# A two-layer hybrid decoder step on eight cores: Winograd-form SwiGLU units that keep partial sums in PSUM, and a different order of loading

## Chip, cores and metric

The kernel runs on the 8 NeuronCores of one Trainium2 chip. Every core works on its own 1,024 prompt tokens (plus 2 neighbours and 16 sample tokens, padded to TH = 1,044 columns) with all the weights; nothing passes between cores. The metric is the device time of one execution in microseconds (us), that of the slowest core. Engines: PE (TensorE, with PEld for its weight loads), DVE (VectorE), ACT (ScalarE), POOL (GpSimd) and SP (the sync engine, which issues DMAs).

## The reference, cut to what matters

```python
h = x
for i in range(2):
    h = h + 0.5 * swiglu(rmsnorm(h, g1[i]), w_gate, w_up, w_down)     # ffn1: D 2048 -> 5632 -> 2048
    a = rmsnorm(h, g2[i])
    h = h + (gmlp(a) if i == 0 else short_conv(a))                    # a mixer, ends in a 2048x2048 projection
    h = h + 0.5 * swiglu(rmsnorm(h, g3[i]), w_gate, w_up, w_down)     # ffn2
    h = h + sigmoid(rmsnorm(h, g4[i]) @ w_ple_gate) * (p[i] @ w_ple_proj)
y = rmsnorm(h, g_fin)
# swiglu(x) = (silu(x @ w_gate) * (x @ w_up)) @ w_down ;  rmsnorm(x, g) = x * rsqrt(mean(x*x) + 1e-6) * g
```

All seven norms need the mean of squares over the 2,048 channels of every token before anything that is scaled by it can leave PSUM.

## The kernel before, in words

The residual `h` stays in SBUF, transposed: 16 chunks of 128 channels by 1,044 tokens in f32. Stages follow each other: ffn1, gMLP mixer, ffn2, PLE (the gated embedding) for layer 0; ffn1, short convolution, ffn2, PLE for layer 1; then the last norm and the stores.

An **FFN** (`ffn`, four times) is cut into five pieces of the 44 blocks of 128 hidden channels (8, 8, 8, 10, 10). A piece is 4 or 5 pairs of a gate unit and an up unit, then 8 down units, which add the piece's share to `h`. A **unit** (`unit`) multiplies a 2x2 block of matrices with seven products (Winograd's form of Strassen) instead of eight: `product(L[n], R[n], slot, nk, start)` issues nk x 2 matmuls of 261 columns into one of four PSUM slots of two banks. nk is 8 for gate and up units, 4 or 5 for down units ("nk=4", "nk=5"). The order on PE in a steady unit is 1, 5, then product 4 of the unit before (`prev`), 6, 2, 3, 7. Products 1 and 6 grow in slot X, 5 and 3 in Y, 2 in W; 7 and 4 go to X again. ACT copies X after product 1 (buffer t1), Y after 5 (t5) and X after 6 (tU) into SBUF; DVE adds them back when a quarter of the result is done (`evac`, quarter 0 after product 2, 1 after 3, 3 after 7, 2 after 4). A down quarter takes two DVE operations: PSUM + t into t, then t + h into h (quarter 2 takes one). The weights of the next unit need four f16 sums or differences (`prep_weights`), which DVE does all at once between quarter 0 and quarter 1. The first down unit of a piece (`joint`) first runs `prev`, then products 1, 5, 2 without the last k, then with it.

The **norm** sums are made on PE: `norm_sq` squares a finished chunk of h (ACT, f16), `norm_mm` multiplies it by a matrix of ones into banks 6 and 7 (S0, S1), one pair of 512-column matmuls per chunk; `norm_finish` ends it with the last 20 columns, a square root on ACT and a reciprocal on DVE into `rstdF`; `cap` (POOL) makes the bounded scale `sF` for the next FFN's operands, so that these (`make_xt`, eight DVE operations per pair of chunks) can be made while h is finished. In the last piece of an FFN `norm_mm` needs S0 and S1, so `take` leaves slot 3 out (`mode3`) and three slots remain.

**Order** is that of the code: every engine runs its instructions in the order in which the program emits them, and `Sync` puts in a semaphore wait wherever an operand isn't ready. Weights come by DMAs that POOL's queue issues (`wissue`, converting f32 to f16 or bf16), two units ahead, into three buffers; inputs come by SP's queue. At the start three weight blocks are issued, then the sixteen chunks of x on SP; all sixteen must be there before `sF` is known and the first `make_xt` can run. `ple` and `out_proj` are plain loops over 16 output chunks with 48 matmuls of 348 columns each and a `norm_mm` of the chunk before.

## Time and profile before

| | us |
|---|---|
| runs of the kernel | 5914.86, 5426.52, 5427.72; median 5427.72 |
| profiled execution | 5414.32 |
| its span on the slowest core (core 3) | 5413.3 |
| spans of the eight cores | 5399.7 to 5413.3 |
| mean granted TensorE clock of the cores | 0.966 to 0.969 |

The span is the time between the first and the last instruction of a core; 1.0 us lies around it. The profiled execution is 13.4 us under the median. A busy share counts the time in which an engine has an instruction in flight; matmuls overlap, so PE's share is not the share of its peak.

### The profile page before, as it was taken

The numbers are of one execution on the slowest core, as the hardware profiler recorded it, in microseconds if no ns is written. First come the engines' busy times: TensorE is split into PE (matmuls) and PEld (weight loads), VectorE is DVE, ScalarE is ACT, GpSimd is POOL, SyncE is SP. The second block draws the span as 40 slices with busy tenths as digits, with TensorE's granted clock in tenths as the row PEclk, the third lists the DMA queues.
The fourth block names the chain that finished last, engine by engine and source line by source line (L and its number), as shares of the span: only waits on it lengthen the run. The fifth ranks groups of instructions, "written<-read, shape, count | busy, mean of one in ns | idle before, by whom it ended". The sixth has DMA issues, their size and how long they took to land.

```text
span 5413.3 us, 93678 instructions; the slowest of 8 cores (5399.7 to 5413.3 us)
## 1 busy us (share of the span) xinstructions
PE 4700.5 (87%) x37432; PEld 3654.8 (68%) x37432; DVE 3337.6 (62%) x5675; ACT 1157.1 (21%) x1891; POOL 531.0 (10%) x597
## 2 busy tenths in 40 slices
PE   2998899786998998997888899987999898899875
PEld 0777778654667777785567778775666777787643
DVE  4677766526357677665577777664444677776545
ACT  1222222323112222223222222222001222222222
POOL 2000000120100000002200000002111000000122
PEclk9999999987999999999999999999999999999988
DMA  3344444262753343342644445434777344344345
GB/s 89 65 81 75 71 72 86 48 63 29 70 75 69 69 83 71 71 87 36 64 77 71 71 67 88 74 67 50 75 75 75 67 80 71 67 80 77 60 49 99
DMA packets 362893, 380.60 MB, mean 70 GB/s; under 512 B 314064, under 2 KB 314704, under 8 KB 339920
## 3 DMA queue, kind: packets, MB, share of 16 engines
q0 software_dynamic: 354592, 355.52, 44.7%
q1 hardware_dynamic: 7872, 19.08, 1.1%
q8 instruction: 303, 4.96, 0.4%
q14 instruction: 126, 1.03, 0.1%
HBM read 721.22 MB, written 8.96 MB: 135 GB/s over the span
## 4 chain that ended last, share of the span: by engine, by line
PE 59%; DVE 23%; issue 12%; ACT 3%; DMA 2%; DVEq 1%; POOL 1%; SPq 0%; ACTq 0%; POOLq 0%
PE ps L545 39%; PE ps L400 18%; DVE tb_v L308 9%; DVE nw_v L308 7%; ACT tb_v L320 2%; DVE h_v L308 1%; PE ps L433 1%; DVE rstdF_v L496 1%; DMA h_v<-xin 1%; DVE sig_v L308 1%; DVEq L115 1%; DVE buf_v L312 1%; DVE st_v L829 0%; DVE yo_v L312 0%; DVE hop_v L308 0%
## 5 line engine op out<-in xcount | busy, mean ns | idle before, releaser
L545 PE MATMUL ps<-xop_v,raw_v 128*128 128x261 f16 x11264 | 1401.2, 279 | 108.6 <-DVE tb_v L308 56.5
L545 PEld LDWEIGHTS ps<-xop_v,raw_v 128*128 128x128 f16 x11264 | 1108.0, 99 | 324.4 <-issue 134.7
L308 DVE TENSOR_TENSOR tb_v<-ps,tb_v 128x522 f32<-128x522 f32 x1008 | 702.6, 697 | 767.2 <-PE ps L545 718.0
L545 PE MATMUL ps<-xop_v,nw_v 128*128 128x261 f16 x8448 | 1053.1, 277 | 57.4 <-ACT tb_v L320 38.8
L320 ACT ACTIVATE tb_v<-ps 128x522 f32<-128x522 f32 x1008 | 597.2, 603 | 2072.6 <-PE ps L545 2064.4
L545 PEld LDWEIGHTS ps<-xop_v,nw_v 128*128 128x128 f16 x8448 | 823.7, 98 | 216.8 <-issue 80.4
L545 PE MATMUL ps<-hop_v,raw_v 128*128 128x261 f16 x5632 | 736.6, 278 | 165.8 <-DVE tb_v L308 165.8
L400 PE MATMUL ps<-xn_v,wsl_v 128*128 128x348 bf16 x5376 | 824.5, 315 | 44.2 <-DVE sig_v L308 22.2
L400 PEld LDWEIGHTS ps<-xn_v,wsl_v 128*128 128x128 bf16 x5376 | 525.1, 98 | 342.3 <-issue 56.2
L545 PEld LDWEIGHTS ps<-hop_v,raw_v 128*128 128x128 f16 x5632 | 548.7, 99 | 299.4 <-issue 200.3
L545 PE MATMUL ps<-hop_v,nw_v 128*128 128x261 f16 x4224 | 572.2, 280 | 9.7 <-ACT tb_v L320 7.9
L545 PEld LDWEIGHTS ps<-hop_v,nw_v 128*128 128x128 f16 x4224 | 418.3, 99 | 98.7 <-issue 23.2
L320 ACT ACTIVATE tb_v<-tb_v 128x522 f32<-128x522 f32 x352 | 225.0, 639 | 746.4 <-DVE tb_v L308 746.3
L308 DVE TENSOR_TENSOR h_v<-tb_v,h_v 128x522 f32<-128x522 f32 x480 | 337.2, 703 | 51.4 <-DVE tb_v L308 1.8
L308 DVE TENSOR_TENSOR h_v<-ps,h_v 128x522 f32<-128x522 f32 (+1 forms) x256 | 159.2, 632 | 338.7 <-PE ps L545 196.4
L320 ACT ACTIVATE sqt_v<-h_v 128x1024 f16<-128x1024 f32 x136 | 143.7, 1057 | 933.6 <-DVE h_v L308 925.5
L312 DVE SCALAR_TENSOR_TENSOR sgr_v<-tb_v,rstdF_v 128x522 f16<-128x522 f32 x352 | 245.6, 698 | 94.8 <-ACT tb_v L320 94.6
L433 PE MATMUL ps<-sqt_v,ones_h_v 128*128 128x512 f16 x288 | 99.3, 431 | 189.6 <-ACT sq_v L320 136.2
L400 PE MATMUL ps<-buf_v,wsl_v 128*128 128x348 bf16 x1536 | 237.0, 313 | 8.5 <-DVE buf_v L308 8.5
L371 POOL DMA_DIRECT2D raw_v<-ffn_d x160 | 85.7, 536 | 1407.7 <-PE ps L545 1407.7
L308 DVE TENSOR_TENSOR nw_v<-nw_v,raw_v 128x1024 f16<-128x1024 f16 (+2 forms) x336 | 195.8, 583 | 35.8 <-DVE nw_v L308 0.9
L400 PEld LDWEIGHTS ps<-buf_v,wsl_v 128*128 128x128 bf16 x1536 | 150.1, 98 | 94.7 <-issue 9.2
(111 smaller groups left out, 2740.0 us busy)
## 6 DMA issues: line engine op xcount, KB each, us to landing
raw_v<-ffn_g POOLq DMA_DIRECT2D x88, 1024.0 KB, 9.7
raw_v<-ffn_u POOLq DMA_DIRECT2D x88, 1024.0 KB, 9.4
raw_v<-ffn_d POOLq DMA_DIRECT2D x96, 512.0 KB, 5.3
raw_v<-ffn_d POOLq DMA_DIRECT2D x64, 640.0 KB, 6.8
wsl_v<-c_w_in POOLq DMA_DIRECT2D x48, 512.0 KB, 6.8
wsl_v<-a_w_in POOLq DMA_DIRECT2D x32, 512.0 KB, 7.0
wsl_v<-ple_w_gate POOLq DMA_DIRECT2D x32, 512.0 KB, 7.2
h_v<-xin SPq DMA_DIRECT2D x16, 522.0 KB, 4.3
```

Source lines behind the costliest of these rows:

```text
L115: self.engs[eng].wait_ge(self.sems[k], v)
L308: S.op(eng, [a, b], [out], lambda: e.tensor_tensor(out=out, in0=a, in1=b, op=op))
L312: S.op(eng, [a, b, *more], [out], lambda: e.scalar_tensor_tensor(out=out, in0=a, scalar=scalar, in1=b, op0=op0, op1=op1))
L320: S.op("act", [a, *more], [out], lambda: nc.scalar.activation(out=out, in_=a, func=func, **kw))
L371: S.dma("pool", [], [dst], key, lambda: nc.gpsimd.dma_start(out=dst, in_=src))
L400: last = nc.tensor.matmul(ps[:, pset[ti], 0:tn], lhsT=ws[:, k, :], rhs=rhs[:, k, t0:t0 + tn], start=(k == 0), stop=(k == nk - 1))
L433: S.op("pe", [sq[:, t0:t0 + 512], ones_h[:]], [bank(b)], lambda b=b, t0=t0: nc.tensor.matmul(bank(b), lhsT=ones_h[:], rhs=sq[:, t0:t0 + 51 ...
L496: S.op("dve", [dst[:]], [rstdF[:]], lambda: nc.vector.reciprocal(out=rstdF[:], in_=dst[:]))
L545: last = nc.tensor.matmul(ps[:, 2 * s + a, 0:NS], lhsT=lhs[:, k, :], rhs=rhs[:, k, a * NS:(a + 1) * NS], start=(start and k == 0), stop=(k ...
```

## The change

- **Unit.** In a steady unit ACT copies product 1 from slot X to slot W, PSUM to PSUM; product 2 accumulates on it (`start` False). t1 is no longer needed there, and quarter 0 is evacuated by one DVE operation. All three slots are taken at the unit's start. In down units t5 is added to h by POOL and tU (and t1 in `joint` units) by DVE as soon as they are copied (`early_down`), and every quarter is then one DVE addition of PSUM into h. The four weight sums are spread: one after quarter 0, one after quarter 1, two after quarter 3. In `joint` units `prev` runs between the first parts of products 5 and 2.
- **Norms.** In the FFNs, in `out_proj` and in the last `ple`, the squares are added up in SBUF by DVE (`acc_pair`, `acc_sq`), and three f32 matmuls with a matrix of 1/2048 sum them over the partitions at the end. `norm_mm` remains at the start and in the first `ple`. All four slots serve the last piece. 1/sqrt is made by Ln and Exp on ACT and one Newton step on DVE; `cap` is gone from POOL, and both `make_xn` of a last-piece unit are on ACT.
- **Start.** Chunks of x alternate between SP's and POOL's queue, the first weight block is issued after chunk 3, the second when chunk 11 has landed. The bounded scale comes from the first four chunks, so `make_xt` runs as chunks land; two tiny strided loads go into `cols`.
- **Also.** `ffn_begin` prepares the first unit's weights before the stage before has ended. `ple` runs tile by tile. `gmlp_setup` is spread over three chunks, its eight matmuls go as one block.

```diff
+        def norm_sq(c):
...
+            sq = sqs_std[c % 2]
+            act(sq[:, 0:1024], h[:, c, 0:1024], AF.Square)
+            act(sq3[:, c, :], h[:, c, 1024:TH], AF.Square)
...
+        def acc_sq(c):
...
+            if c == 0:
+                act(nst["acc"][:], h[:, c, :], AF.Square)
                 return
...
+            sq = sqs_std[c % 2]
+            act(sq[:], h[:, c, :], AF.Square)
+            tt("dve", nst["acc"][:], sq[:], nst["acc"][:], ALU.add)
...
+        def h_next(d):
...
             if nst["spec"][0] == "std":
-                make_xn(d, xn_eng)
+                make_xn(d)
             elif nst["spec"][0] == "ffn" and d % 2 == 1:
                 make_xt(d // 2)
...
+        def root(r, t, parts, eps):
...
+            for a, sl in parts:
+                act(r[:, sl], a, AF.Ln, bias=eps)
+            act(r[:], r[:], AF.Exp, scale=-0.5)
+            act(t[:], r[:], AF.Square, scale=0.5 ** 0.5)
+            act(r[:], r[:], AF.Copy, scale=-1.0)
...
+        def newton(v):
+            stt("dve", rstdF[:], v[:], -1.5, rstdF[:], ALU.add, ALU.mult)
...
+        def norm_finish(mode):
...
+            if mode == "acc":
+                for b, (t0, tn) in zip((S0, S1, 5), GROUPS):
+                    S.op("pe", [nst["acc"][:, t0:t0 + tn], mean_f[:]], [bank(b, tn)], lambda b=b, t0=t0, tn=tn: nc.tensor.matmul(
+                        bank(b, tn), lhsT=mean_f[:], rhs=nst["acc"][:, t0:t0 + tn], start=True, stop=True))
+            else:
+                norm_mm(NCH - 1)
+                norm_mm3(5, mean_b, NCH)
+            parts = [(bank(b, tn), slice(t0, t0 + tn)) for b, (t0, tn) in zip((S0, S1, 5), GROUPS)]
+            if kind == "ffn":
...
+                for pb, sl in parts:
+                    stt("dve", sF[:, sl], pb, EPS, s2[:, sl], ALU.add, ALU.mult)
+                root(rstdF, s2, [(sF[:], slice(0, TH))], 0.0)
+                tt("dve", sF[:], sF[:], s2[:], ALU.mult)
+                newton(sF)
+            else:
+                root(rstdF, sF, parts, EPS)
+                for pb, sl in parts:
+                    stt("dve", sF[:, sl], pb, EPS, sF[:, sl], ALU.add, ALU.mult)
+                newton(sF)
             if kind == "std":
-                cap()
...
+                tsc("dve", sF[:], rstdF[:], SMAX, ALU.min)
+                act(s2[:], sF[:], AF.Square)
...
         def out_proj(name, rhs):
+            nst["acc"] = acc_std
...
                 mm_group(ws, 16, rhs, pset)
-                if d > 0:
-                    norm_mm(d - 1)
                 h_add3(d, pset)
-                h_final(d)
-            norm_finish()
...
+                if d == NCH - 1:
+                    ffn_begin()
+                h_next(d)
+                acc_sq(d)
+            norm_finish("acc")
...
+        def ffn_begin():
...
+            i = wst["used"]
+            wpump(i)
+            prep_weights(i)
+            prep_step(4)
...
+            X, Y, W = (fst["free"].pop(0) for _ in range(3))
...
+            t1 = None
+            if first or joint:
+                t1, t5 = tnew(), tnew()
+                for ks in ([[k] for k in range(nk)] if first else [list(range(nk - 1)), [nk - 1]]):
                     for n, s in ((1, X), (5, Y), (2, W)):
                         product(L[n], R[n], s, nk, True, ks=ks)
+                        if n == 5 and prev is not None:
+                            prev()
+                            prev = None
                 copy(t1, X)
                 copy(t5, Y)
...
+                tell(0, t1)
+                tell(3, t5)
+            else:
+                t5 = tnew()
+                product(L[1], R[1], X, nk, True)
+                act(slot_ap(W), slot_ap(X), AF.Copy)
                 product(L[5], R[5], Y, nk, True)
                 copy(t5, Y)
...
+                tell(3, t5)
+                prev()
             wst["used"] += 1
             wpump(i + 2)
             tU = tnew()
             product(L[6], R[6], X, nk, False)
             copy(tU, X)
...
+            tell(1, tU)
+            run("late_act")
+            if t1 is None:
+                product(L[2], R[2], W, nk, False)
+            if i + 1 < len(plan) and plan[i + 1][0] == "ffn":
+                prep_weights(i + 1)
             evac(0, t1, slot_ap(W))
             fst["free"].append(W)
...
+            prep_step()
             product(L[3], R[3], Y, nk, False)
...
             evac(1, tU, slot_ap(Y))
             fst["free"].append(Y)
+            prep_step()
             product(L[7], R[7], X, nk, False)
...
             evac(3, t5, slot_ap(X))
+            prep_step(2)
...
+            def hq(d2, q):
+                mi, ni = quarter[q]
+                return h[:, 2 * d2 + mi, ni * NH:(ni + 1) * NH]
+
+            def early_down(d2):
+                def early(q, t):
+                    tt("pool" if q == 3 else "dve", hq(d2, q), t[:], hq(d2, q), ALU.add)
+                return early
+
+            def acc_pair(d2):
+                a, b = sqs_ffn
+                if d2 == 0:
+                    tt("dve", acc_ffn[:], a[:], b[:], ALU.add)
+                else:
+                    tt("dve", a[:], a[:], b[:], ALU.add)
+                    tt("dve", acc_ffn[:], a[:], acc_ffn[:], ALU.add)
+
             def evac_down(d2, final):
                 def evac(q, t, psl):
...
+                    hh = hq(d2, q)
+                    tt("dve", h2(hh), psl, h2(hh), ALU.add)
+                    if not final:
+                        return
+                    if q == 1:
+                        run("late")
+                        done(2 * d2)
+                    elif q == 2:
+                        fst["late_act"].append(lambda: done(2 * d2 + 1))
+                        fst["late"].append(lambda: acc_pair(d2))
+
+                def done(d):
+                    act(sqs_ffn[d % 2][:], h[:, d, :], AF.Square)
+                    h_next(d)
                 return evac
...
             fst["prev"]()
             fst["prev"] = None
...
+            run("late_act")
+            run("late")
+            norm_finish("acc")
...
-                mm_group(ws, 16, xn, PA, tile_major=(d == 0))
-                if d > 0:
+                mm_group(ws, 16, xn, PA, tile_major=True)
+                if d > 0 and mode == "pe":
                     norm_mm(d - 1)
...
+            elif step == 2:
+                S.op("dve", [ident_f[:]], [ident_b[:]], lambda: nc.vector.tensor_copy(out=ident_b[:], in_=ident_f[:]))
+                for hh in range(8):
+                    tt("dve", wmT[:, hh, :], wsn[:, hh, :], tri_f[:], ALU.mult)
+            elif step == 3:
+                def emit():
+                    last = None
+                    for hh in range(8):
+                        last = nc.tensor.matmul(ps[:, (S0, S1)[hh // 4], (hh % 4) * 128:(hh % 4 + 1) * 128], lhsT=ones_b[:],
+                                                rhs=wmT[:, hh, :], start=True, stop=True)
+                    return last
...
         for c in range(NCH):
...
+            if c % 2 == 0:
+                load(("x", c), h[:, c, :], xin[c])
+            else:
+                S.dma("pool", [], [h[:, c, :]], ("x", c), lambda c=c: nc.gpsimd.dma_start(out=h[:, c, :], in_=xin[c]))
+            if c == 3:
+                wpump(0)
+        S._wait_all("pool", {("x", 11): 16})
+        wpump(1)
...
+        for c in range(NCH):
+            norm_sq(c)
+            if c < 4:
+                norm_mm(c, mean_q, (0, 1), 0, 3)
+            norm_mm(c) if c < NCH - 1 else None
+            if c == 3:
+                norm_mm3(2, mean_q, 4)
+                for b, (t0, tn) in enumerate(GROUPS):
+                    act(sF[:, t0:t0 + tn], bank(b, tn), AF.Ln, bias=EPS)
+                act(sF[:], sF[:], AF.Exp, scale=-0.5)
+                tsc("dve", sF[:], sF[:], SMAX, ALU.min)
+                act(s2[:], sF[:], AF.Square)
+                make_xt(0)
+            if c % 2 == 1 and c > 1:
+                make_xt(c // 2)
+            if c == 7:
+                ffn_begin()
+        norm_finish("pe")
```

## Rows read from the trace of the kernel before

**Rows 1.** Engines over the whole span, page part 1: busy us (share) xinstructions.

```profile
PE 4700.5 (87%) x37432; PEld 3654.8 (68%) x37432; DVE 3337.6 (62%) x5675; ACT 1157.1 (21%) x1891; POOL 531.0 (10%) x597
```

**Rows 2.** Waits: engine, line, for whom: us in total, times, longest us.

```profile
PE ps L545 <- DVE tb_v L308: 222.2, 148, 2.9
PE ps L433 <- ACT sq_v L320: 136.2, 68, 6.2
PE ps L545 <- ACT tb_v L320: 46.7, 104, 0.8
...
PE ps L400 <- DMA pT_v<-pin: 25.9, 2, 13.8
...
PE ps L400 <- DVE sig_v L308: 22.2, 28, 1.3
...
PE ps L768 <- DVE wmT_v L308: 9.6, 8, 2.1
...
PE ps L400 <- DMA wsl_v<-c_w_in: 8.0, 1, 8.0
```

**Rows 3.** Stretches: from:to, length, busy us by engine (x), PE clock, DMA share, GB/s.

```profile
300.90:406.40 105.50, 100.92 (x866) 84.62 (x864) 71.94 (x119) 22.69 (x38) 4.75 (x9) 0.99 0.42 76
249.63:282.48 32.85, 26.12 (x224) 21.64 (x225) 24.66 (x45) 7.29 (x12) 2.12 (x4) 1.00 0.39 65
801.43:847.26 45.83, 40.64 (x350) 33.87 (x351) 32.11 (x55) 9.11 (x15) 2.64 (x5) 1.00 0.46 81
```

**Rows 4.** The four FFNs' last down stages, 8 units each, as stretches: their sum.

```profile
sum 442.80, PE 320.85 PEld 238.74 DVE 203.57 ACT 162.20 POOL 103.70; mean PE 80.21 PEld 59.68 DVE 50.89 ACT 40.55 POOL 25.93
```

**Rows 5.** Timeline of an nk=4 down unit: start, us, engine line, operation [idle before <-releaser].

```profile
246.36 0.42 DVE L308 TENSOR_TENSOR nw_v<-nw_v,raw_v 128x512 f16<-128x512 f16 x1
...
248.79 0.70 DVE L308 TENSOR_TENSOR tb_v<-ps,tb_v 128x522 f32<-128x522 f32 x1
...
249.63 1.07 PE L545 MATMUL ps<-hop_v,raw_v 128*128 128x261 f16 x8 [1.68 <-DVE tb_v L308]
...
250.54 1.07 PE L545 MATMUL ps<-hop_v,nw_v 128*128 128x261 f16 x8
...
251.71 0.61 ACT L320 ACTIVATE tb_v<-ps 128x522 f32<-128x522 f32 x1 [3.05 <-PE ps L545]
```

**Rows 6.** Timeline of a last-piece down unit.

```profile
1042.32 1.06 ACT L320 ACTIVATE sqt_v<-h_v 128x1024 f16<-128x1024 f32 x1 [6.20 <-DVE h_v L308]
...
1043.39 1.15 ACT L320 ACTIVATE xn_v<-h_v,colt_v 128x1044 bf16<-128x1044 f32 x1
...
1043.52 0.59 PE L433 MATMUL ps<-sqt_v,ones_h_v 128*128 128x512 f16 x2 [2.72 <-ACT sq_v L320]
```

**Rows 7.** Timeline of the start.

```profile
7.36 56.71 SPq L323 DMA_DIRECT2D h_v<-xin  x16
...
70.50 6.68 DVE L496 RECIPROCAL rstdF_v<-sqc_v 128x1044 f32<-128x1044 f32 x1 [2.00 <-ACT sqc_v L320]
...
88.61 0.60 PE L545 MATMUL ps<-xop_v,raw_v 128*128 128x261 f16 x2 [18.62 <-DVE xop_v L312]
...
105.49 0.59 PE L545 MATMUL ps<-xop_v,raw_v 128*128 128x261 f16 x2 [3.65 <-DVE xop_v L312]
...
107.85 1.52 POOL L308 TENSOR_TENSOR xop_v<-hg_v,sF_v 128x522 f16<-128x522 f32 x1 [24.69 <-DVE xop_v L308]
108.15 1.51 DVE L308 TENSOR_TENSOR xop_v<-xop_v,xt_v 128x522 f16<-128x522 f16 x1
...
127.04 5.81 PE L545 MATMUL ps<-xop_v,nw_v 128*128 128x261 f16 x48
```

**Rows 8.** Groups by line and operation: busy us, mean ns of one, idle before.

```profile
L308 DVE TENSOR_TENSOR h_v<-pletmp_v,h_v 128x1044 f32<-128x1044 f32 x32 | 39.9, 1246 | 3.3
...
L871 PE MATMUL ps<-vsf_v,ones_f_v 128*128 128x32 f32 x32 | 7.0, 402 | 0.0
```

More of the change, by code:

```diff
@@ L479, in h_final @@
                 make_xt(d // 2)
-        def norm_finish():
-            kind = nst["spec"][0]
-            norm_mm(NCH - 1)
-            def emit3():
-                last = None
-                for c in range(NCH):
-                    last = nc.tensor.matmul(ps[:, 5, 0:TH - 1024], lhsT=ones_h[:], rhs=sq3[:, c, :], start=(c == 0),
-                                            stop=(c == NCH - 1))
-                return last
-            S.op("pe", [sq3[:], ones_h[:]], [bank(5, TH - 1024)], emit3)
-            dst = sqc if kind == "std" else rstdF
-            for b, (t0, tn) in zip((S0, S1, 5), GROUPS):
-                act(dst[:, t0:t0 + tn], bank(b, tn), AF.Sqrt, bias=EPS, scale=256.0 / D)
-            S.op("dve", [dst[:]], [rstdF[:]], lambda: nc.vector.reciprocal(out=rstdF[:], in_=dst[:]))
+        def root(r, t, parts, eps):
[4 more added lines that the diff above has]
+            act(r[:], r[:], AF.Copy, scale=-1.0)
@@ L553, in flush @@
         def flush():
-            q, fst["defer"] = fst["defer"], []
-            for f in q:
-                f()
-        def stats_step():
-            q = fst["stats"]
-            while q and q[0][0] <= 0:
-                norm_mm(q.pop(0)[1])
-            for e in q:
-                e[0] -= 1
+            run("defer")
+        def ffn_begin():
+            fst.update(free=[0, 1, 2, 3], prev=None, defer=[], late=[], late_act=[], n=0, nw={}, prep=[], nt=NT, ready=True)
+            i = wst["used"]
+            wpump(i)
+            prep_weights(i)
+            prep_step(4)
         def prep_weights(i):
@@ L574, in prep_weights, with prep_step, run, unit @@
             s1, s2, s4 = (fl(nw[:, q, 0:nk]) for q in range(3))
-            tt("dve", s1, a21, a22, ALU.add)
-            tt("dve", s2, s1, a11, ALU.subtract)
-            tt("dve", a21, a11, a21, ALU.subtract)
-            tt("dve", s4, a12, s2, ALU.subtract)
+            fst["prep"] = [lambda: tt("dve", s1, a21, a22, ALU.add),
+                           lambda: tt("dve", s2, s1, a11, ALU.subtract),
+                           lambda: tt("dve", s4, a12, s2, ALU.subtract),
+                           lambda: tt("dve", a21, a11, a21, ALU.subtract)]
             fst["nw"][i] = nw
-        def take():
-            if fst["mode3"] and 3 in fst["free"]:
-                fst["free"].remove(3)
-            return fst["free"].pop(0)
-        def unit(ent, rhs, evac, first=False, joint=False, prep_next=True):
+        def prep_step(n=1):
+            for _ in range(min(n, len(fst["prep"]))):
+                fst["prep"].pop(0)()
+        def run(name):
+            q, fst[name] = fst[name], []
+            for f in q:
+                f()
+        def unit(ent, rhs, evac, early=None, first=False, joint=False):
             i = wst["used"]
             assert plan[i] == ent
-            if i not in fst["nw"]:
-                wpump(i)
-                prep_weights(i)
             nk = ent[4]
@@ L663, in ffn @@
         def ffn(nm, l, xo, ho):
[L664 removed]
+            assert fst["ready"]
+            fst["ready"] = False
             quarter = [(0, 0), (0, 1), (1, 0), (1, 1)]
@@ L758, in ple @@
                 tt("dve", h[:, d, :], tmp[:], h[:, d, :], ALU.add)
-                h_final(d)
-            norm_finish()
-        def gmlp_setup(wmT, bias2, wsn, bsb):
-            load(("g", 0), wsn[:].rearrange("p h t -> p (h t)"), wst_in)
-            load(("g", 1), bsb[:].rearrange("p h t -> p (h t)"), bass.AP(a_b_s.tensor, 0, [[0, 128], [1, 8 * 128]]))
-            for hh in range(8):
-                b = (S0, S1)[hh % 2]
-                tt("dve", wmT[:, hh, :], wsn[:, hh, :], tri_f[:], ALU.mult)
-                S.op("pe", [wmT[:, hh, :], ones_b[:]], [ps[:, b, 128:256]], lambda: nc.tensor.matmul(
-                    ps[:, b, 128:256], lhsT=ones_b[:], rhs=wmT[:, hh, :], start=True, stop=True))
-                for c in (2 * hh, 2 * hh + 1):
-                    stt("dve", bias2[:, c, :], ps[:, b, 128:256], gcol(G_LNB, c), bsb[:, hh, :], ALU.mult, ALU.add,
-                        more=[gcol(G_LNB, c)])
+                if d == NCH - 1 and l == 0:
+                    ffn_begin()
```

212 lines of the change are left out of this document (77 added, 135 removed).

## The prediction, made before the change was run

> **What bounds the kernel now.** I read the engines' shares first. PE is in use for 87% of the span, DVE for 62% [rows 1]; no engine is full, so I look for what PE waits for. In the list of waits DVE's buffer additions stand first (222.2 us in 148 waits), then the squares on ACT that `norm_mm` waits for (136.2 in 68), ACT's copies (46.7 in 104), the embeddings' load, PLE's gate, the gMLP setup and one weight load [rows 2]. Third, the stretches say where. One product of an nk=4 unit starts 0.91 us after the one before (249.63 to 250.54, rows 5): 8 matmuls, 0.1138 us each, at a granted clock of 1.00, that is 2.4 GHz. With that price gate and up units are near PE's pace: 8 units in 105.5 us, 13.19 each, where 7 x 16 x 0.1138 = 12.74 is the floor [rows 3]. Four nk=4 units take 32.85, 8.21 each against 6.37; five nk=5 units 45.83, 9.17 against 7.96 [rows 3]. The last down stages take 442.8 us for 32 units, 13.84 each against 7.96 [rows 4]. And PE does nothing for the stage before 88.61, and reaches product 6 only inside the run of products 5, 6 and 3 that starts at 127.04, at about 128.9 [rows 7]. So the loss sits in the down units, in the last pieces and at the start, and in each of them DVE, or ACT for the squares, ends the wait.
>
> **Start: -68.** Before, DMAs of x occupy SP's queue from 7.36 to 64.07; then come the reciprocal (6.68) and `make_xt`, 4.2 us per pair ((105.49 - 88.61) / 4), the last pairs slower on POOL [rows 7]. After, the scale needs four chunks. At the old pace (56.71 / 16 = 3.5 us each, one queue, sharing with weights) and at twice that on two queues they land between 9 and 16 us; squares, sums, Ln, Exp and the bound add about 6. I take 17.5, then 8 x 4.2 of `make_xt` and 2.7 of weight sums: 54. The last chunk lands between 40 and 60, by the same two paces plus one weight block; under 50 it is hidden behind DVE. Behind it PE has its square sums and products 1, 5 and 2 (DVE's last `make_xt` in the way), ACT its Ln, Exp, Square and Copy (about 1.1 each, as ACT's 1,044-wide xn takes 1.15, rows 6) ahead of the copy of product 1. Product 6 at 61 instead of 129. If x lands at 60 it is 72, so the gain is 55 to 72.
>
> **Down units outside the last piece: -162.** The wait is one chain: product 4 of the unit before reads its slot only when DVE has read quarter 3 of it (0.70 at 248.79, and PE starts 0.14 after its end, rows 5); DVE comes to it behind two additions for quarter 0, four weight sums of 0.42 and two for quarter 1. The change leaves five evacuation operations instead of seven and moves two sums behind quarter 3. From the start of product 4: product 6 ends after 1.82, its copy after 2.7 (0.61 each on ACT, 1.17 after product 6's start, rows 5), then early addition, quarter 0, one sum, quarter 1, one sum and quarter 3 end at 6.0 to 6.2. The next product 4 is due at 6.37, so PE becomes the limit with little to spare. I take 0.24 left over per nk=4 unit and 0.2 per nk=5 unit: 84 x 1.6 + 28 x 1.0 = 162 (7 steady units in each of 12 and 4 stages). Bounds: 187 with nothing left over, 70 if half stays.
>
> **Unknown operations here.** The copy from PSUM to PSUM isn't in the trace; its nearest row is ACT's copy of the same size into SBUF, 0.61 [rows 5]; I take 0.6, with 0.5 and 1.2 as ends. PE meets it before product 6; products 5 and 4 lie between (1.82 at nk=4), so up to 1.4 it costs nothing. POOL's addition is like its 1.52 [rows 7]; ends 0.7 (DVE's price) and 3.0. It runs after the copy of t5, at 2.7 to 4.3 of the unit, while quarter 3 is read from 4.8 on: hidden; at 3.0 it would push quarter 3 by 0.9. Behind it in POOL's queue stands the next weight DMA, 1.5 us later than before, still two units ahead of use: nothing.
>
> **Gate and up units, joint units: -70.** ACT's copies come late behind Silu once in each pair (the 46.7 in rows 2; 13.19 - 12.74 = 0.45 per unit on average). Quarter 0 loses one DVE operation and the sums are spread, so Silu of quarter 3 runs some 2 us sooner, and what waits for the copy is now product 6, two products later: 40 of it goes. In 20 joint units `prev` no longer stands ahead of everything; PE's 2.6 us wait there falls to about 1.1: 30. Ends 35 and 90.
>
> **Last pieces: -129.** Gone are 32 x 2 waits for squares (2.72 in the one shown, rows 6) and the three-slot rotation. New are two DVE additions per unit (1,044 wide: 0.7 to 1.25 for the bf16 pair, 1.25 for the f32 sum, rows 8) and ACT does both xn. A new chain sets the period: copy of product 6 (0.61), early addition 0.70, quarter 0 0.70, a sum 0.45, quarter 1 0.70, pair and sum 1.95, then ACT, since the square overwrites what the pair read: Square 1.06, xn 1.15 [rows 6], the next unit's copy of product 1 0.61, and its product 6 1.14: 9.1, with handoffs 9.8. 442.8 - 32 x 9.8 = 129. Ends: 8.6 (DVE alone, -167) and 11.3 (-81).
>
> **Norm sums outside the FFNs: -20.** 45 pairs of 512-column matmuls go (15 in each `out_proj` and in the last `ple`); by columns 0.1138 x 512 / 261 = 0.22 each.
>
> **Mixers and PLE: -41.** POOL has no `cap` and no xn, so the embeddings' load and the early weight blocks are issued as soon as their place is free: 25.9 + 8.0. The gMLP setup's 9.6 goes behind other matmuls. Tile by tile, PLE's gate leaves PSUM before the last tile is multiplied: 16 of 22.2 [rows 2]. Against it, after each FFN the squares of the last chunk, the pair's additions and three f32 matmuls now stand ahead of the mixer on PE, some 4.5 us, four times: 18. The f32 matmuls: a 32-column one takes 402 ns [rows 8], latency for the most part; ends 0.5 us for all three (f16's pace) and 3.5 (four times the columns at 1.2 GHz); I take 2.
>
> **What it costs elsewhere: +13.** In `out_proj` the last chunk's weight sums (2.7), `make_xt` (4.2) and f32 addition (1.25) stand in a row on DVE, and the f32 matmuls wait for them with the FFN's first products behind: 5 us, twice. At the end of the kernel the chain from the last h to rstdF is 3 us longer (additions and f32 matmuls against the reciprocal saved). Ends 5 and 30.
>
> **Sum.** -68 - 162 - 70 - 129 - 20 - 41 + 13 = -477. 5414 - 477 = 4937 in the profiled execution's terms; the median lies 13 higher: **4950 us**.
>
> **Rivals.**
>
> *POOL and DVE block each other.* While POOL adds (107.85, 1.52), a DVE operation on two SBUF operands that otherwise takes 0.42 takes 1.51 [rows 5, 7]. If the 160 new additions meet early additions or weight sums, each costs up to 1.1 on the DVE chain that has only 0.2 spare: 112 steady units x 1.1 + 32 x 1.1 = 158, so 5110. Against it: in my timeline POOL is done at 4.3 and the early addition starts at 4.6. The Trainium skill, page "SBUF — State Buffer", section "Who interferes with whom", states this as a rule: the port pair that the two share is locked for a whole instruction and the loser waits. This trace agrees, as the two rows show.
>
> *The wait only moves.* Fewer DVE operations, but quarter 3 still ends when it did, since the early addition waits for the copy of product 6. Then the down units outside the last piece gain half and the last pieces stop at 11.3: +81 + 48, and 50 more from joint units and the start: 5130.
>
> *The scheme doesn't do what it says* at the down units: slot rotation makes PE wait for the copy into W, nothing there is gained, only start, norms and PLE: 5428 - 68 - 20 - 41 + 13 - 40, about 5270; with a late x also above 5319.
>
> *Slower: the copy into PSUM.* It stands on PE's path in 312 steady units (172 of nk=8, 84 of nk=4, 56 of nk=5). Beyond 3.3, 1.5 and 1.9 us each microsecond of it is lost. At 4.2 us it costs 172 x 0.9 + 84 x 2.7 + 56 x 2.3 = 510 and eats the whole gain; at 5 us the time is about 5700. For it: no row shows ACT writing PSUM. Against it: it is seven times 0.61 for the same elements.
>
> **How the numbers follow.** Forecast 0.70, POOL lock 0.13, wait moves 0.07, scheme fails 0.07 (half of it above 5319), slower 0.03. The terms' ends give the forecast 4850 to 5060; with the first rival the range goes to 5120, which leaves some 0.2 outside. 2% of 5428 is 109, about what a measurement of this kernel can tell from no change; faster is below 5319: 0.93, same 0.04, slower 0.03.
>
> **What would show it.** Product 6 near 61 us; nk=4 units of 6.4 to 6.7 and nk=5 ones of 8.0 to 8.3, with no PE wait for DVE's buffer additions; last-piece units near 9.8, PE waiting for ACT's copy; gate and up units at 12.75; no wait for the embeddings; f32 matmuls of about 2 us after each FFN. Wrong if ACT's PSUM copy is over 1.4, if POOL's additions run over 2 us, if x lands after 55, or if denser PE work lowers the granted clock below the 1.00 of the dense stretches [rows 3].

## The result and the profile after

The changed kernel takes 4834.07 us in its profiled execution (4836.01 and 4855.65 in two others) against 5413 to 5428 before: ratio 0.893, 95% interval 0.889 to 0.897. That is 580 us less where 477 were forecast; the time lies 16 us under the low end of the range. Executions in which one die ran at a lower clock are left out here and below; the profiles of two kernels (sums at once, the new start) are of such executions, and in the tables a core of the other die stands for them.

The engines over the span (core 2, 4832.9 us), which answers to [rows 1]: PE's share rises from 87 to 94%, DVE's hardly moves.

```profile
PE 4558.6 (94%) x37150; PEld 3627.0 (75%) x37150; DVE 3068.1 (63%) x5342; ACT 1216.8 (25%) x1851; POOL 567.0 (12%) x707
```

PE's waits, as [rows 2] (us in total, times, longest). The 222.2 us for DVE's additions into buffers are 0.2, and 31.0 for its additions into `h`, which a down unit's quarters now take at once: some 25 of these stand in the last pieces and 6 in nk=4 units. The embeddings' load and `c_w_in` are no longer in the list; the largest is now the sum of squares at the end of a norm (seven of the nine norms):

```profile
PE ps L499 <- DVE acc_v L310: 45.9, 7, 10.2
...
PE ps L562 <- DVE h_v L310: 31.0, 36, 2.8
PE ps L562 <- DVE sF_v L314: 24.9, 3, 19.4
...
PE ps L562 <- ACT ps L322: 11.2, 28, 0.4
PE ps L562 <- ACT tb_v L322: 10.3, 23, 1.6
...
PE ps L397 <- DVE sig_v L310: 1.6, 7, 0.2
...
PE ps L562 <- DVE tb_v L310: 0.2, 1, 0.2
```

Here are stretches of the same stages as in [rows 3]. The first starts at the same matmul and ends ahead of product 4 of its last unit, which now runs later (850 matmuls for 866); the others are four and five whole units, from product 1 to product 1. The last line is the sum of the four last down stages. It is not cut like [rows 4], which starts behind product 4 of the last up unit, 3.16 us into each stage; cut alike, the stages took 455.4 us before and 348.4 after.

```profile
228.71:325.30 96.59, 96.59 (x850) 82.96 (x848) 63.05 (x103) 22.75 (x38) 4.23 (x8) 1.00 0.44 79
190.87:216.36 25.49, 25.49 (x226) 21.87 (x224) 18.63 (x37) 7.22 (x12) 6.50 (x8) 1.00 0.52 86
679.95:719.79 39.84, 39.84 (x352) 34.22 (x350) 24.63 (x47) 9.02 (x15) 8.13 (x10) 1.00 0.47 82
...
sum 348.36, PE 288.50 PEld 227.33 DVE 230.54 ACT 191.70 POOL 61.01; mean PE 72.13 PEld 56.83 DVE 57.63 ACT 47.92 POOL 15.25
```

In the three stretches PE is busy without a break: four nk=4 units in 25.49 us are 6.37 each, five nk=5 units 7.97. An nk=4 unit (start, us, engine line, operation, idle before) shows why, beside [rows 5]: the copy into PSUM takes 0.59, POOL's addition 1.10, and quarter 3 has been read at 198.87 (198.18 + 0.69), 0.20 us before product 4 starts at 199.07.

```profile
192.10 0.59 ACT L322 ACTIVATE ps<-ps 128x522 f32<-128x522 f32 x1 [3.09 <-PE ps L562]
...
193.72 1.10 POOL L310 TENSOR_TENSOR h_v<-tb_v,h_v 128x522 f32<-128x522 f32 x1 [4.75 <-ACT tb_v L322]
...
195.48 0.70 DVE L310 TENSOR_TENSOR h_v<-tb_v,h_v 128x522 f32<-128x522 f32 x1 [0.91 <-ACT tb_v L322]
...
198.18 0.69 DVE L310 TENSOR_TENSOR h_v<-ps,h_v 128x522 f32<-128x522 f32 x1
...
199.07 1.07 PE L562 MATMUL ps<-hop_v,raw_v 128*128 128x261 f16 x8
```

To size every term I took, on the slowest core of both traces, the time from the first matmul of a unit's product 1 (in a joint unit, of whatever comes first) to the same point of the next unit, and summed by kind. Times in us; the last column is the prediction's term.

| part | before | after | difference | forecast |
|---|---|---|---|---|
| start, to product 6 of the first unit | 129.0 | 74.2 | -54.8 | -68 |
| 84 nk=4 and 28 nk=5 units | 675.5 + 252.2 | 549.9 + 223.7 | -154.1 | -162 |
| 156 gate and up units after a piece's first, 16 first ones, 16 joint units | 2117.6 + 206.8 + 155.0 | 1991.6 + 190.5 + 140.2 | **-157.1** | **-70** |
| 32 last-piece units | 433.0 | 310.5 | -122.5 | -129 |
| end of the four FFNs | 22.4 | 37.9 | +15.5 | +18 |
| gMLP, sconv and both PLEs | 1049.2 | 948.6 | -100.6 | -66 (41 + 18 and 7 of the norm sums) |
| `out_proj`, first units of the other FFNs, the end | 367.0 | 360.5 | -6.5 | 0 (+13, and 13 of the norm sums) |

The differences add up to the 580 us between the two spans; the rest of the first unit takes 5.5 us in both. The parts of the unit are undone one by one below. The new start, the new norms and the new order in PLE were not undone: what they are worth is read from the traces alone.

### The profile page after: what moved, and what is told of

Read it like the earlier page. It is cut to its first block, busy times and chain, and to the rows that moved or that the text cites. A ratio compares the mean times of both kernels' runs of the same rounds, so it can differ in the third digit from the quotient of the medians.

```text
span 4832.9 us, 93315 instructions; the slowest of 8 cores (4827.8 to 4832.9 us)
## 1 busy us (share of the span) xinstructions
PE 4558.6 (94%) x37150; PEld 3627.0 (75%) x37150; DVE 3068.1 (63%) x5342; ACT 1216.8 (25%) x1851; POOL 567.0 (12%) x707
## 4 chain that ended last, share of the span: by engine, by line
PE 86%; DVE 6%; issue 4%; ACT 2%; DMA 1%; DVEq 0%; POOL 0%; ACTq 0%; SPq 0%; POOLq 0%
PE ps L562 66%; PE ps L397 19%; DVE h_v L310 1%; DVE buf_v L314 1%; DMA raw_v<-ffn_g 1%; ACT xn_v L322 1%; PE ps L499 1%; DVE st_v L878 1%; DVE yo_v L314 1%; ACT tb_v L322 0%; DVE nw_v L310 0%; DVE acc_v L310 0%; DVE hop_v L310 0%; DVE xop_v L314 0%; DMA h_v<-xin 0%
## 5 line engine op out<-in xcount | busy, mean ns | idle before, releaser
L562 PE MATMUL ps<-xop_v,raw_v 128*128 128x261 f16 x11264 | 1381.6, 276 | 29.2 <-DVE sF_v L314 24.9
L310 DVE TENSOR_TENSOR h_v<-ps,h_v 128x522 f32<-128x522 f32 (+1 forms) x736 | 493.5, 674 | 253.0 <-PE ps L562 152.1
L322 ACT ACTIVATE tb_v<-ps 128x522 f32<-128x522 f32 x696 | 417.6, 604 | 824.2 <-PE ps L562 823.7
L562 PE MATMUL ps<-hop_v,nw_v 128*128 128x261 f16 x4224 | 558.4, 276 | 19.1 <-ACT ps L322 11.2
L322 ACT ACTIVATE ps<-ps 128x522 f32<-128x522 f32 x312 | 183.8, 589 | 888.4 <-PE ps L562 832.8
L310 DVE TENSOR_TENSOR tb_v<-ps,rstdF_v 128x522 f32<-128x522 f32 x172 | 120.8, 702 | 356.3 <-PE ps L562 356.3
L310 DVE TENSOR_TENSOR tb_v<-ps,tb_v 128x522 f32<-128x522 f32 x356 | 248.6, 698 | 115.5 <-PE ps L562 113.4
L310 POOL TENSOR_TENSOR h_v<-tb_v,h_v 128x522 f32<-128x522 f32 x160 | 176.7, 1104 | 1176.5 <-ACT tb_v L322 1161.6
L310 DVE TENSOR_TENSOR h_v<-tb_v,h_v 128x522 f32<-128x522 f32 x180 | 126.5, 703 | 198.6 <-ACT tb_v L322 198.6
L310 DVE TENSOR_TENSOR hop_v<-ps,sgr_v 128x522 f16<-128x522 f32 x176 | 123.3, 701 | 191.0 <-PE ps L562 191.0
L322 ACT ACTIVATE sqt_v<-h_v 128x1044 bf16<-128x1044 f32 (+1 forms) x141 | 150.5, 1067 | 364.3 <-DVE h_v L310 292.9
```

The lines of the kernel that those rows point to most:

```text
L310: S.op(eng, [a, b], [out], lambda: e.tensor_tensor(out=out, in0=a, in1=b, op=op))
L322: S.op("act", [a, *more], [out], lambda: nc.scalar.activation(out=out, in_=a, func=func, **kw))
L562: last = nc.tensor.matmul(ps[:, 2 * s + a, 0:NS], lhsT=lhs[:, k, :], rhs=rhs[:, k, a * NS:(a + 1) * NS], start=(start and k == 0), stop=(k ...
```

## The experiments

Kernels made from the one before are told by what was added to it, those made from the one after by what was changed in it. Mean length of a unit in us, from the traces as above:

| kernel | time, us | gate, up (156) | joint (16) | nk=4 (84) | nk=5 (28) | last piece (32) |
|---|---|---|---|---|---|---|
| before | 5414.3 | 13.57 | 9.69 | 8.04 | 9.01 | 13.53 |
| before + joint order | 5372.6 | 13.28 | 9.96 | 8.04 | 9.01 | 13.52 |
| before + spread sums | 5140.7 | 13.02 | 8.48 | 7.24 | 8.17 | 11.70 |
| before + copy in PSUM | 5217.9 | 12.98 | 8.44 | 7.35 | 8.30 | 13.48 |
| before + all three | 5058.6 | 12.81 | 8.79 | 6.59 | 7.97 | 11.67 |
| after | 4834.1 | 12.77 | 8.76 | 6.55 | 7.99 | 9.70 |
| after, sums at once | 5005 (core) | 12.77 | 8.95 | 7.54 | 8.29 | 11.45 |
| after, no copy in PSUM | 4846.5 | 12.77 | 9.07 | 6.66 | 7.99 | 9.79 |
| after, old joint order | 4869.9 | 12.98 | 8.48 | 6.55 | 7.99 | 9.68 |
| after, quarter 3 early on DVE | 4835.2 | 12.77 | 8.76 | 6.53 | 7.99 | 9.70 |
| after, five copies | 5318.3 | 13.69 | 8.76 | 8.46 | 9.48 | 13.25 |
| after, pair into the odd buffer | 4827.8 | 12.77 | 8.76 | 6.57 | 7.99 | 9.35 |
| after, squares late | 4801.0 | 12.77 | 8.78 | 6.55 | 7.99 | 8.51 |
| that and a new start | 4793.3 | 12.77 | 8.79 | 6.60 | 7.99 | 8.51 |

### Before + joint order

```diff
-            if joint and prev is not None:
+            if joint and prev is not None and fst["mode3"]:
                 prev()
...
                     for n, s in ((1, X), (5, Y), (2, W)):
                         product(L[n], R[n], s, nk, True, ks=ks)
+                        if n == 5 and prev is not None:
+                            prev()
+                            prev = None
```

> The kernel before with one edit: in 16 of the 20 joint units (not in the last pieces) the product 4 of the unit before stands behind the first part of product 5 instead of ahead of everything. Theory A (the joint loss was counted too small): the trace of before has the last up unit of a stage at 16.2 to 16.4 us where the up units before it take 13.38, so 2.8 us are lost there each time, and all of it goes: 16 x 2.8 = 45 us less, the last up unit at 13.4, the joint unit itself at 9.3 or less, 5360 to 5370 us. Theory B (the prediction's sizing, 1.5 us each): 24 us less, 5390. If the wait only moves behind the first products: no change, and the joint unit is longer by what the up unit gains.

5371.0 and 5372.6 us, 42 less (no interval). Gate and up units are 45.2 us shorter in all, theory A's 2.8 us a time and not the 1.5 of the prediction. The 16 joint units, which A had at 9.3 or less, are 4.4 longer in all, so that 2.55 a time are left.

### Before + spread sums

```diff
-            tt("dve", s1, a21, a22, ALU.add)
-            tt("dve", s2, s1, a11, ALU.subtract)
...
+            fst["prep"] = [lambda: tt("dve", s1, a21, a22, ALU.add),
...
             evac(0, t1, slot_ap(W))
...
+            prep_step()
             product(L[3], R[3], Y, nk, False)
...
             evac(1, tU, slot_ap(Y))
...
+            prep_step()
...
             evac(3, t5, slot_ap(X))
+            prep_step(2)
```

> The kernel before with one edit: the four weight sums are spread (one after quarter 0, one after quarter 1, two after quarter 3). Theory A (DVE's place of quarter 3 sets the period of a down unit, and Silu's place that of gate and up units): quarter 3 is read 2 sums sooner, 0.84 us in an nk=4 unit, so 8.21 becomes 7.4; nk=5 9.17 becomes 8.2; up units 13.38 and gate units 12.97 become 12.8 to 13.0; in sum 84 x 0.84 + 28 x 0.96 + 40 to 70 = 140 to 170 us less, 5245 to 5275. Theory B (the wait only moves: the sums then delay the next unit's quarter 0): half of that in the down units, nothing in gate and up, 50 us less.

Ratio to before 0.947 (0.939 to 0.954): 274 us less, far over both expectations, from a change of order that adds and removes no operation. Gate and up units reach 12.77 except the last of a stage (14.7 to 14.8); last-piece units gain 1.83 each, which no theory had and no run here explains. PE's two largest waits shrink from 222.2 and 136.2 to:

```profile
PE ps L433 <- ACT sq_v L320: 100.9, 68, 5.8
PE ps L545 <- DVE tb_v L308: 97.4, 94, 1.9
```

### Before + copy in PSUM

```diff
+            direct = not (first or joint or fst["mode3"])
...
-                copy(t1, X)
+                if direct:
+                    act(slot_ap(W), slot_ap(X), AF.Copy)
+                else:
+                    copy(t1, X)
...
+            if direct:
+                product(L[2], R[2], W, nk, False)
             evac(0, t1, slot_ap(W))
```

> The kernel before with one edit: in steady units outside the last pieces ACT copies product 1 from slot X to slot W in PSUM, product 2 accumulates there, quarter 0 takes one DVE operation less. Theory A: DVE's chain ahead of quarter 3 is 0.6 to 0.7 shorter: nk=4 units at 7.5 to 7.6, nk=5 at 8.5, gate and up units 0.1 to 0.3 shorter; 84 x 0.65 + 28 x 0.65 + 136 x 0.2 = 100 us less, 5315. Rival (the copy from PSUM to PSUM stands on PE's path): nk=4 units at 8.2 or longer with PE waiting for ACT's copy, time the same or longer.

0.962 (0.947 to 0.976), 196 us less; the last pieces, left out of the edit, stay. One operation less ahead of quarter 3 does nearly what two sums less do: nk=4 7.35 against 7.24, gate and up 12.98 against 13.02.

### Before + all three

The three edits above together.

> The kernel before with the three edits together (16 joint units, spread sums, copy in PSUM), but with its old start, norms, evacuation of quarters 1 and 3 by two operations, and last pieces. Theory A: gate and up units reach 12.77 to 12.8, joint wait gone, nk=4 units at 6.4 to 6.9, nk=5 at 8.0: 130 to 150 us less in gate, up and joint units and 120 to 150 in down units, together 250 to 300, 5115 to 5165; less than the sum of the three alone, since PE's floor ends the gain. Theory B (70 in gate, up and joint units, the rest of the extra gain sits in norms, mixers and a higher granted clock): 190 to 220 less, 5195 to 5225, with gate and up units still over 12.9.

0.931 (0.918 to 0.945), 356 us less; the three alone add up to 512. Gate, up and joint units give 150 us (119.1 + 16.3 + 14.5), nk=4 and nk=5 units 151.5, last pieces 60. Theory B asked for gate and up units over 12.9; they are at 12.81. So the loss that the prediction put at 70 was there, in those units, in the kernel before. The whole is more than theory A's 300 by the last pieces, which it didn't count.

### After, sums at once

```diff
             evac(0, t1, slot_ap(W))
             fst["free"].append(W)
-            prep_step()
+            prep_step(4)
```

> The kernel after, with the four weight sums again all at once behind quarter 0. Theory A (what counts is where quarter 3 stands in DVE's queue): in the trace of after quarter 3 of an nk=4 unit is read 0.20 us before product 4 of that unit may start, and two sums of 0.42 come ahead of it, so 0.6 us are lost per nk=4 unit (7.0 instead of 6.37), little in nk=5; gate and up units return to 12.9 to 13.0, as in the kernel before with the copy in PSUM alone; last pieces 0.5 to 1 longer; together 90 to 130 us more than after, 4925 to 4965. Rival (the shorter evacuation has made the spreading needless): less than 20 more.

Core 3 has a span of 5004.8 us, 172 more than after, where 90 to 130 were expected; the fastest whole execution took 5041 us. nk=4 units are 1.0 longer, last-piece units 1.75, gate and up units unchanged, against the expectation. The timeline of an nk=4 unit shows the last two of the four sums, then quarters 1 and 3 in one row, and PE waiting 0.85 for the second:

```profile
193.75 0.43 DVE L310 TENSOR_TENSOR nw_v<-raw_v,nw_v 128x512 f16<-128x512 f16 x1
...
194.09 0.42 DVE L310 TENSOR_TENSOR raw_v<-raw_v 128x512 f16<-128x512 f16 x1
194.43 1.30 DVE L310 TENSOR_TENSOR h_v<-ps,h_v 128x522 f32<-128x522 f32 x2
...
195.88 1.07 PE L562 MATMUL ps<-hop_v,raw_v 128*128 128x261 f16 x8 [0.85 <-DVE h_v L310]
```

### After, no copy in PSUM

```diff
-                t5 = tnew()
+                t1, t5 = tnew(), tnew()
                 product(L[1], R[1], X, nk, True)
-                act(slot_ap(W), slot_ap(X), AF.Copy)
+                copy(t1, X)
+                tell(0, t1)
...
-            if t1 is None:
-                product(L[2], R[2], W, nk, False)
+            if not (first or joint):
+                product(L[2], R[2], W, nk, True)
```

> The kernel after, with product 1 of steady units again copied to SBUF (t1), product 2 started afresh, and one more DVE operation per unit (the addition of t1, in down units as soon as it is copied). Theory A: DVE has 0.7 more ahead of quarter 3: nk=4 units at 6.8 to 7.0, nk=5 unchanged at 8.0, gate and up units at 12.9 to 13.0 as with spread sums alone, last-piece units 9.9 to 10.2: 70 to 110 us more than after. Rival (it is only a tidier route): less than 15 more. Second rival (the writes from ACT into PSUM cost PE something): faster than after.

4846.5 to 4849.8 us, 0.893 (0.887 to 0.899) of before: 13 more than after, the first rival, and no more than after's own executions differ (4834 to 4856). nk=4 units are 0.1 longer, 9 us in all. The addition of t1 costs so little because in these units DVE makes it in time in which it waited for PE in the kernel after, as in the next run but one.

### After, old joint order

```diff
+            if joint:
+                prev()
+                prev = None
             X, Y, W = (fst["free"].pop(0) for _ in range(3))
```

> The kernel after, with product 4 of the last up unit again ahead of everything in the 20 joint units. Theory A (DVE's queue sets that wait, not the order on PE; spread sums and the copy in PSUM have each cut it from 2.8 to about 1.2 with the old order): last up unit 13.8 to 14.3, joint unit 0.3 shorter, 10 to 25 us more than after. Rival (the order is what removes it): 2.8 x 20 = 56 more.

4869.9 and 4870.6, 0.897 (0.889 to 0.905): 35 us more, between the two: the last up unit of a stage takes 14.4 to 14.5 instead of 12.77, the joint unit 0.28 less. PE waits 20 times, 30.4 us in all, as here:

```profile
328.98 1.99 PE L562 MATMUL ps<-xop_v,raw_v 128*128 128x261 f16 x16 [1.49 <-DVE tb_v L310]
```

### After, quarter 3 early on DVE

```diff
-                    tt("pool" if q == 3 else "dve", hq(d2, q), t[:], hq(d2, q), ALU.add)
+                    tt("dve", hq(d2, q), t[:], hq(d2, q), ALU.add)
```

> The kernel after, with the early addition for quarter 3 on DVE instead of POOL (POOL then adds nothing to h). Theory A (POOL takes load off DVE and disturbs nothing; DVE has 0.2 us to spare in an nk=4 unit): nk=4 units at 6.6 to 6.9, nk=5 unchanged, last-piece units 9.6 to 10.1, together 30 to 70 us more than after. Rival of the prediction (POOL and DVE block each other): 0 to 50 us less than after, DVE's additions beside POOL's shorter than now.

4835.2 to 4838.9, 0.891 (0.885 to 0.897): no change. 160 additions of 0.70 more on DVE cost nothing, so theory A falls; and taking POOL's away gains nothing. In an nk=4 unit of the kernel after DVE stands for 0.70 and 0.91 us around there (the second ahead of the row at 195.48 above), and the addition fits into that.

### After, five copies

```diff
-                act(slot_ap(W), slot_ap(X), AF.Copy)
+                for _ in range(5):
+                    act(slot_ap(W), slot_ap(X), AF.Copy)
```

> The kernel after, with the copy of product 1 from PSUM to PSUM made five times in a row (0.59 us each, so about 2.4 us more on ACT per steady unit). It prices the prediction's slower rival: the copy costs nothing up to a slack of 3.3 us in gate and up units, 1.5 at nk=4 and 1.9 at nk=5. Theory A: gate and up units unchanged at 12.77; nk=4 units 1.2 to 1.5 longer (7.6 to 7.9), nk=5 0.8 to 1.0 longer, last-piece units 2.0 to 2.4 longer since ACT is on their chain; together 170 to 220 us more than after. Rival (the slack is larger, ACT's copies overlap with each other): under 100 more. Second rival (ACT writing PSUM disturbs PE's accumulation): gate and up units longer too.

5318.3 and 5323.2: 484 us more, over twice the expectation. The five take 3.32 us, 2.73 more than one. nk=4 units are 1.91 longer and nk=5 units 1.49, near 3.32 less the slacks of 1.5 and 1.9. In up units the slack is smaller than the prediction's 3.3, since the copy stands behind Silu (first of the two rows from its timeline) and starts 1.9 us behind the end of product 1: they become 14.3, while gate units stay at 12.9. In last pieces, where ACT is on the chain, the units are 3.55 longer.

```profile
286.16 0.64 ACT L322 ACTIVATE tb_v<-tb_v 128x522 f32<-128x522 f32 x1 [1.80 <-DVE tb_v L310]
...
286.71 3.32 ACT L322 ACTIVATE ps<-ps 128x522 f32<-128x522 f32 x5
```

Its PE waits have this in the first place, with 11.2 us in after:

```profile
PE ps L562 <- ACT ps L322: 406.3, 248, 3.4
```

### After, pair into the odd buffer

```diff
-                    tt("dve", a[:], a[:], b[:], ALU.add)
-                    tt("dve", acc_ffn[:], a[:], acc_ffn[:], ALU.add)
+                    tt("dve", b[:], a[:], b[:], ALU.add)
+                    tt("dve", acc_ffn[:], b[:], acc_ffn[:], ALU.add)
```

> The kernel after, with the pair's sum of a last-piece unit written over the odd chunk's squares instead of the even one's, so ACT's next Square waits for DVE's first addition (0.69) and no more for the second (1.25). Theory A (the last piece's period is the loop of ACT and DVE that the prediction named; in the trace of after PE waits 0.40 us there for ACT's copy and 0.75 for quarter 3): the wait for ACT goes, the loop through DVE (early addition, quarter 0, sum, quarter 1, pair, sum of squares, sum, quarter 3) remains at 8.9 to 9.1 instead of 9.44: 10 to 16 us less than after, 4818 to 4825. Rival (DVE alone sets the period): no change at 9.44. Second rival (ACT alone sets it): 8.3 or less, 30 us less.

4827.8 to 4834.8, spans of 4817.1 to 4826.6 against 4827.8 to 4832.9: the last-piece units lose 11.2 us together (9.70 to 9.35 in the mean, 9.44 to 8.88 in the steady part), as theory A had it; in whole executions so small a step is not settled.

### After, squares late, and a new start

```diff
-                    if q == 1:
-                        run("late")
-                        done(2 * d2)
+                    if q == 1:
+                        done(2 * d2)
...
             prep_step(2)
+            run("late")
```

There are three buffers for squares (even chunks take two in turn) and one t buffer less. The second kernel also runs `make_xt` 5 to 7 of the start behind DVE's reading of the sums instead of ahead of it:

```diff
-            if c % 2 == 1 and c > 1:
+            if c % 2 == 1 and 1 < c < 10:
                 make_xt(c // 2)
...
-        norm_finish("pe")
+        norm_finish("pe", lambda: [make_xt(i) for i in range(5, KP)])
```

> The kernel after, with the two additions of squares moved behind quarter 3 and the last two weight sums, and three buffers for squares so that ACT's Square waits for none of them. Theory A: the DVE loop loses 1.94 us and PE's floor of 7.97 sets the last-piece units: 8.0 to 8.3 instead of 9.44, 28 units x 1.2 to 1.4 = 30 to 40 us less than after, 4795 to 4805. Rival (ACT's Square and xn, 2.2 us, still stand ahead of the copy of product 1): 8.6 to 8.9, 15 to 25 us less.

> The version before this one, and the start changed: DVE reads the sums of squares out of PSUM ahead of the last three make_xt instead of behind them, so that product 2 gets its slot. In the trace of after PE stands from 46.6 to 66.57 us for that reading, after one of eight steps of the first products, and product 6 comes at about 74 us. Theory A: product 6 at 67 to 69, 5 to 7 us less than the version before this one, about 4790. Rival (PE still stands for the last make_xt and the rest of the first products is hidden behind it): under 3 us less.

4799.3 and 4801.0 us for the first, 4793.3 for the faster execution of the second (4826.8 for the profiled one): 35 and 41 us less than after, without an interval; the 6 between the two are less than the spread of the first one's cores (4788.7 to 4799.9). Last-piece units are at 7.97 in the steady part, and PE waits for nothing there. Here is one of them on DVE and ACT: the pair's sum now runs behind quarter 3 and the sums, and the copy into PSUM starts when xn is done, in time for product 6.

```profile
905.99 0.69 DVE L310 TENSOR_TENSOR h_v<-ps,h_v 128x522 f32<-128x522 f32 x1
...
907.40 0.70 DVE L310 TENSOR_TENSOR sqt_v<-sqt_v,sqt_v 128x1044 bf16<-128x1044 bf16 x1
907.80 0.58 ACT L322 ACTIVATE ps<-ps 128x522 f32<-128x522 f32 x1
```

With the new start PE stands 6.86 us after the first step instead of 19.36, and product 6 comes at 67.6 us instead of 75.7 in the first of the two kernels (7.38 and 67.8 on core 0 of the other die):

```profile
53.62 1.03 PE L564 MATMUL ps<-xop_v,raw_v 128*128 128x261 f16 x4 [6.86 <-DVE sF_v L314]
```

## Why the prediction was wrong, and where it was right

**The failed step: "Gate and up units, joint units: -70".** It measured -157.1; with that in its place the prediction's own sum would be -564 and the time near 4850, the low end of its range. The units after were forecast right (12.75, they are 12.77); those before were read wrong. The prediction divided the 105.50 us of [rows 3] by 8 units, 13.19 each, and set 12.74 against it. But that row holds 866 matmuls and not 8 x 112 = 896, as the stretch was cut behind the first two products of its first unit. 866 x 0.1138 = 98.6, so 6.9 us were lost in it and not 3.6. PE's waits in the stretch hold 4.4 of that, the joint wait among them:

```profile
PE ps L545 <- DVE tb_v L308: 2.6, 1, 2.6
PE ps L545 <- ACT tb_v L320: 1.8, 4, 0.5
```

Measured from product 1 to product 1 the units before take 12.97 and 13.38 in turn, and 16.2 to 16.8 for the last of a stage; mean 13.57. So 13.19 was by luck near the 13.18 of the steady units, and what it hid stands at the ends of the stages. The 157.1 are 71.2 in the 20 last up units (3.56 each), where the prediction had 30 for the joint wait; 54.8 in the other 136, for its 40; 16.3 in the first gate units behind a down stage and 14.9 in the 16 joint units (0.93 each), for which it had nothing. That the gain comes from these units, and not from elsewhere, is shown: with the three edits of the unit alone, on the old start, norms and mixers, they give 150 of the 157.

**Down units: the chain was right, the credit in part wrong.** From the start of product 4 (192.69 in the unit above) to the end of quarter 3 (198.87) the unit after takes 6.18, as forecast (6.0 to 6.2). The prediction credited this to five operations instead of seven, plus two moved sums. But the three edits alone, with the old two operations for quarters 1 and 3, reach 6.59 and 7.97, where the kernel after has 6.55 and 7.99. With the rest of the change in place, undoing the order costs 172 us, undoing the copy in PSUM 13, putting POOL's additions on DVE nothing. So it was not DVE's load as such that PE waited for, but the operations between the last thing that DVE itself waits for and quarter 3. On the old kernel either the spread or the copy alone takes most of that wait (274 and 196 us), and they overlap.

**Right.** Down units: 6.55 and 7.99 against 6.6 and 8.2, -154.1 for -162. Last pieces: -122.5 for -129, by the chain named, though the numbers agree in part by luck. The 442.8 of [rows 4] held the 22.4 of the FFNs' ends and lacked 12.6 at the stages' starts; and the 9.8 was meant for the steady period, which is 9.44, while the mean of 9.70 comes from 8.6 to 10.4 in the first three units of a stage and 13.4 to 13.7 in the last. The chain: Square waits for the sum of squares, the copy into PSUM for Square and xn, PE for the copy and for quarter 3:

```profile
902.10 1.25 DVE L310 TENSOR_TENSOR acc_v<-sqt_v,acc_v 128x1044 f32<-128x1044 bf16 x1
...
903.44 1.07 ACT L322 ACTIVATE sqt_v<-h_v 128x1044 bf16<-128x1044 f32 x1 [2.66 <-DVE acc_v L310]
...
904.42 1.15 ACT L322 ACTIVATE xn_v<-h_v,colt_v 128x1044 bf16<-128x1044 f32 x1
904.50 1.30 PE L562 MATMUL ps<-hop_v,raw_v 128*128 128x261 f16 x10 [0.75 <-DVE h_v L310]
...
905.47 0.58 ACT L322 ACTIVATE ps<-ps 128x522 f32<-128x522 f32 x1
...
906.00 0.58 ACT L322 ACTIVATE tb_v<-ps 128x522 f32<-128x522 f32 x1
...
906.20 1.30 PE L562 MATMUL ps<-hop_v,nw_v 128*128 128x261 f16 x10 [0.40 <-ACT ps L322]
```

The late squares show that this chain held the period: with it broken, 7.97. The copy into PSUM took 0.59 (0.6 taken), POOL's addition 1.10 (1.52 taken), the end of an FFN 3.9 us more each (4.5 taken), although the f32 matmuls run 3.61 to 4.00 and not 2: the granted clock is 0.50 to 0.57 there, so mostly at the lower level (1.2 GHz), and the prediction's end of 3.5 was nearer.

**Start: -54.8 for -68.** x as a whole was not late (the last chunk landed at 39.1, for 40 to 60), but the scale was. It needs the first four chunks, and the two of them on POOL's queue landed at 17.9 and 20.9, where 9 to 16 were forecast for all four; so the first `make_xt` runs at 26.7 and not 17.5, and the last ends at 65.1. Then a wait that the prediction missed: product 2's slot holds the sum of the last 20 columns, and DVE reads it behind all of `make_xt`. PE did one of eight steps and stood:

```profile
20.99 0.22 ACT L322 ACTIVATE sq_v<-h_v 128x20 bf16<-128x20 f32 x1 [0.79 <-DMA h_v<-xin]
...
26.71 1.43 DVE L314 SCALAR_TENSOR_TENSOR xop_v<-h_v,colt_v,sF_v 128x522 f16<-128x522 f32 x2 [0.17 <-DVE sF_v L319]
...
65.06 1.37 DVE L314 SCALAR_TENSOR_TENSOR sF_v<-ps,s_v 128x512 f32<-128x512 f32 x3
...
66.57 1.03 PE L562 MATMUL ps<-xop_v,raw_v 128*128 128x261 f16 x4 [19.36 <-DVE sF_v L314]
```

**Mixers and PLE: 35 more than forecast.** PE's idle time in these four stages fell by 75.0 us (141.2 to 66.2) and its busy time by 25.8 (908.0 to 882.3). Of the idle time some 60 were forecast; by the waits, 5.8 more went for `a_w_in`, 2.9 for the PLE gate's weights and 4.6 of the gate beyond the 16 taken. Of the busy time 7 are the norm sums of the last PLE. The rest goes with a higher granted clock (0.86, 0.98, 0.93 and 0.93 before in gMLP, the short convolution and the two PLEs, 0.88, 1.00, 0.99 and 0.99 after): fewer matmuls ran at half pace. No run tries that by itself. The first units of the three other FFNs gave 15 where 5 us were to be lost twice (6.6 and 8.2 behind the two `out_proj`, 0.4 behind the PLE): PE's three waits for their weight sums, 18.6 us before, are gone. `out_proj` lost 7.

**The rivals.** POOL and DVE hardly met: in the trace of after, DVE operations on two SBUF operands overlap POOL's additions by 0.16 us at most, so the first rival was not put to the test there. The wait did not move, the scheme did what it says, and the copy, at 0.59, was far from the 4.2 of the slower rival; that rival's slack for up units was too large, as the five copies show.

## What to carry to other kernels

Count the instructions of a stretch before dividing it by units: a floor is its own matmul count times the pace, and a period is best taken from one event to the same event. When one engine waits for another that is only 62% busy, ask which operation it waits for and what stands in the queue between that and the last thing for which the other engine waits itself. Spreading the four sums, two of them behind that operation, with no work saved, was worth 274 us of 5414, while 160 additions put back where the other engine waits anyway cost nothing. Experiments that add one part to the old kernel and take one from the new give different prices (196 and 13 us for the same copy), because the parts removed the same wait.

## What the hardware showed that was not expected

Five copies from PSUM to PSUM in a row on ACT take 3.32 us, 0.68 apart, while a copy into SBUF starts 0.53 after a single one (905.47 and 906.00 in the last-piece unit above). POOL's f32 addition takes 1.10 us, also beside DVE operations that read PSUM; in the kernel with late squares it overlaps DVE's 1.25 us addition of two SBUF operands by 0.38 to 0.40 in 19 cases and takes 1.34 to 1.36 there, and DVE's, which started first, keeps its 1.25. That one of the two waits is the rule of the Trainium skill's page "SBUF — State Buffer", section "Who interferes with whom", cited in the prediction; in these 19 cases it was POOL. Six f32 matmul instructions for 1,044 columns take 3.61 us at a granted clock of 0.57 and 4.00 at 0.50.
